# Summing the squares of the FFN norms on VectorE before one TensorE matmul

## What was changed

In the FFN norms the square on ScalarE is done as two halves of four feature blocks. A new step `sum` on VectorE adds the eight bf16 blocks of squares: three adds of two blocks (1024 elements a partition) into an fp32 tile, and one add of 512 elements that leaves a bf16 block. `stat` is then one matmul over that block. `sum` and `stat` are separate steps of the chain, so that each norm takes one more up step. The norms of the mixers are as before.

```diff
@@ ffn_order
     def pre(ji):
         for sb in range(2):
             n = k.norm("ht", (ji, sb))
+            k.SUMMED.add(n)
             yield ("sq", n, "x", (ji, sb))
+            yield None
+            yield ("sum", n)
             yield None
             yield ("stat", n)
             yield None
@@
     def post(ji):
         for sb in range(2):
             n = k.norm("post", (("f", ji, sb), 7))
+            k.SUMMED.add(n)
             yield ("sq", n, "y", (ji, sb))
+            yield None
+            yield ("sum", n)
             yield None
             yield ("stat", n)
             yield None
@@
+def act_square_halves(k, n, src):
+
+    if n >= 2 and n - 2 in k.SUMMED:
+        k.act.wait_ge(*k.s("sqsum")(n - 2))
+    for half in range(2):
+        kcs = slice(4 * half, 4 * half + 4)
+        k.nc.scalar.activation(out=k.SQ[n % 2][:, kcs, :], in_=src[:, kcs, :],
+                               func=AF.Square).then_inc(*k.s("sqh").inc((n, half)))
+
+
+def dve_square_sum(k, n):
+
+    dve, add = k.dve, k.nc.vector.tensor_tensor
+    sq, two, sig = k.SQ[n % 2], k.SQ2, k.s("sqadd")
+    dve.wait_ge(*k.s("sqh")((n, 0)))
+    if n - 1 in k.SUMMED:
+        dve.wait_ge(*k.s("sqsum")(n - 1))
+    add(out=two[:, :, :], in0=sq[:, 0:2, :], in1=sq[:, 2:4, :], op=ALU.add).then_inc(*sig.inc((n, 0)))
+    dve.wait_ge(*k.s("sqh")((n, 1)))
+    dve.wait_ge(*sig((n, 0)))
+    add(out=two[:, :, :], in0=two[:, :, :], in1=sq[:, 4:6, :], op=ALU.add).then_inc(*sig.inc((n, 1)))
+    dve.wait_ge(*sig((n, 1)))
+    add(out=two[:, :, :], in0=two[:, :, :], in1=sq[:, 6:8, :], op=ALU.add).then_inc(*sig.inc((n, 2)))
+    dve.wait_ge(*sig((n, 2)))
+    if n - 2 in k.SUMMED:
+        dve.wait_ge(*k.s("stat")(n - 2))
+    add(out=k.SQS[n % 2][:, :], in0=two[:, 0, :], in1=two[:, 1, :], op=ALU.add).then_inc(*k.s("sqsum").inc(n))
+
+
+def pe_stat_summed(k, n):
+    k.pe.wait_ge(*k.s("sqsum")(n))
+    if n >= 2:
+        k.pe.wait_ge(*k.s("std")(n - 2))
+    k.nc.tensor.matmul(k.PS[6 + n % 2][:, :], lhsT=k.ones_m[:, :], rhs=k.SQS[n % 2][:, :], start=True,
+                       stop=True).then_inc(*k.s("stat").inc(n))
@@ pe_ffn
         if st[0] == "stat":
-            pe_stat(k, st[1])
+            pe_stat_summed(k, st[1])
@@ act_ffn (the same for k.YT)
-                act_square(k, n, k.XT[:, :, tok:tok + 512])
+                act_square_halves(k, n, k.XT[:, :, tok:tok + 512])
@@ dve_ffn
-        if st[0] == "ht":
+        if st[0] == "sum":
+            dve_square_sum(k, st[1])
+        elif st[0] == "ht":
@@ home
         k.SG = [t("SG", [128, 512]) for _ in range(2)]
+        k.SQ2 = t("SQ2", [128, 2, 512])
+        k.SQS = [t("SQS", [128, 512], BF16) for _ in range(2)]
```

More of the change, by code:

```diff
@@ L264, in act_ffn @@
                     act.wait_ge(*k.s("xadd")((ji - 2, sb, 3)))
-                act_square(k, n, k.XT[:, :, tok:tok + 512])
+                act_square_halves(k, n, k.XT[:, :, tok:tok + 512])
             else:
                 act.wait_ge(*k.s("ysum")(down_index(ji, 1, 7, sb)))
-                act_square(k, n, k.YT[:, :, sb * 512:(sb + 1) * 512])
+                act_square_halves(k, n, k.YT[:, :, sb * 512:(sb + 1) * 512])
         elif st[0] == "std":
@@ L1719, in __init__ @@
         self.RSTD_USE, self.AN_USE, self.SHARED_BANK = [], [], {}
+        self.SUMMED = set()
         self.n_tiles = 0
```

## The computation

```python
def rmsnorm(x, g):
    xf = x.astype(jnp.float32)
    y = xf * lax.rsqrt(jnp.mean(xf * xf, axis=-1, keepdims=True) + NORM_EPS)
    return (y * g.astype(jnp.float32)).astype(x.dtype)

def swiglu(x, w_in, w_out):
    gate, up = jnp.split(x @ w_in, 2, axis=-1)
    return (jax.nn.silu(gate) * up) @ w_out

def macaron_layer(x, mixer, ...):
    x = x + FFN_HALF * rmsnorm(swiglu(rmsnorm(x, ffn1_pre_g), ffn1_w_in, ffn1_w_out), ffn1_post_g)
    x = x + rmsnorm(mixer(rmsnorm(x, mix_pre_g)), mix_post_g)
    x = x + FFN_HALF * rmsnorm(swiglu(rmsnorm(x, ffn2_pre_g), ffn2_w_in, ffn2_w_out), ffn2_post_g)
    return x
```

## Baseline

| quantity | value |
|---|---|
| lowest of two timed runs | 3912.59 us |
| profiled execution, its own time | 3908.77 us |
| profiled execution, span of the slowest core | 3907.7 us |
| PE (TensorE matmul) busy | 3243.1 us (83%), 22640 instructions |
| DVE (VectorE) busy | 1703.3 us (44%), 2714 instructions |
| ACT (ScalarE) busy | 1772.7 us (45%), 2223 instructions |
| norm matmuls, FFN part (L174, `ps<-SQ,ones_m`) | 256, 77.8 us busy |

### Its profile

One profiled execution on the slowest core, in us unless ns is written; L12 is line 12 of the kernel. 1 busy time (PEld: TensorE's weight loads), 2 busy tenths in 40 slices (PEclk: granted clock), 3 DMA queues, 4 the chain that ended last, 5 costly groups with the idle time before them and its releaser, 6 DMA issues.

```text
span 3907.7 us, 61956 instructions; the slowest of 8 cores (3896.7 to 3907.7 us)
## 1 busy us (share of the span) xinstructions
PE 3243.1 (83%) x22640; PEld 1486.7 (38%) x22640; DVE 1703.3 (44%) x2714; ACT 1772.7 (45%) x2223; POOL 517.7 (13%) x663
## 2 busy tenths in 40 slices
PE   6999955477776699999999977789788766499997
PEld 2444422155554244444444433334233211144443
DVE  2123165466764422322324133566666665412413
ACT  2313146566553423231332214578899999313221
POOL 0000012243442000000000000120200100010000
PEclk9999977688876899999999988989999999799998
DMA  6446450000003134344444425445222200144643
GB/s 136 74 77 117 73 105 6 9 3 3 3 3 83 38 61 84 69 76 74 70 74 83 74 41 106 88 80 102 59 53 64 44 33 12 30 72 76 121 75 84
DMA packets 109014, 247.36 MB, mean 63 GB/s; under 512 B 28208, under 2 KB 34864, under 8 KB 108720
## 3 DMA queue, kind: packets, MB, share of 16 engines
q0 software_dynamic: 58336, 180.38, 28.0%
q1 hardware_dynamic: 50384, 63.02, 5.2%
HBM read 398.55 MB, written 25.17 MB: 108 GB/s over the span
## 4 chain that ended last, share of the span: by engine, by line
PE 68%; ACT 10%; DVE 10%; issue 8%; DMA 2%; POOL 1%; DVEq 0%; SPq 0%; ACTq 0%; POOLq 0%
PE ps L229 16%; PE ps L234 15%; PE ps L249 15%; PE ps L962 3%; ACT ATT L1072 3%; ACT E L1054 2%; PE ps L1356 2%; PE ps L174 2%; PE ps L1388 2%; PE ps L953 2%; DVE ACC L1159 2%; PE ps L704 1%; PE ps L1007 1%; PE ps L970 1%; PE ps L999 1%
## 5 line engine op out<-in xcount | busy, mean ns | idle before, releaser
L313 DVE TENSOR_TENSOR ACTT<-SG,ps 128x512 bf16<-128x512 f32 x352 | 242.1, 688 | 1157.9 <-PE ps L234 1095.3
L276 ACT ACTIVATE SG<-ps 128x512 f32<-128x512 f32 x352 | 210.0, 597 | 1069.4 <-PE ps L229 1069.2
L229 PE MATMUL ps<-HT,WIN 128*128 128x512 bf16 x2816 | 670.5, 381 | 10.3 <-DVE HT L300 10.3
L234 PE MATMUL ps<-HT,WIN 128*128 128x512 bf16 x2816 | 666.1, 379 | 0.0
L249 PE MATMUL ps<-ACTT,WOUT 128*128 128x512 bf16 x2816 | 610.4, 379 | 0.0
L229 PEld LDWEIGHTS ps<-HT,WIN 128*128 128x128 bf16 x2816 | 276.6, 98 | 347.3 <-issue 18.8
L234 PEld LDWEIGHTS ps<-HT,WIN 128*128 128x128 bf16 x2816 | 276.0, 98 | 333.7 <-issue 2.6
L249 PEld LDWEIGHTS ps<-ACTT,WOUT 128*128 128x128 bf16 x2816 | 275.5, 98 | 332.3 <-issue 0.3
L1072 ACT ACTIVATE ATT<-ps 128x1024 bf16<-128x1024 f32 (+1 forms) x288 | 277.7, 964 | 82.3 <-PE ps L1007 82.2
L1064 ACT ACTIVATE SP<-E 128x1024 bf16<-128x1024 f32 (+1 forms) x288 | 290.5, 1009 | 41.5 <-ACT E L1054 2.1
L1054 ACT ACTIVATE E<-ps 128x1024 f32<-128x1024 f32 (+1 forms) x288 | 279.2, 970 | 44.5 <-PE ps L990 44.5
(11 more groups left out here) (241 smaller groups left out, 3821.9 us busy)
## 6 DMA issues: line engine op xcount, KB each, us to landing
WIN<-l_ffn_w_in POOLq DMA_DIRECT2D x176, 512.0 KB, 5.2
WOUT<-l_ffn_w_out POOLq DMA_DIRECT2D x128, 352.0 KB, 5.8
WQ<-l_w_qk POOLq DMA_DIRECT2D x32, 512.0 KB, 5.4
XT<-xT SPq DMA_DIRECT2D x32, 256.0 KB, 11.7
xt_spill<-XT SPq DMA_DIRECT2D x32, 256.0 KB, 2.5
XT<-xt_spill SPq DMA_DIRECT2D x32, 256.0 KB, 7.2
WQ<-l_w_v POOLq DMA_DIRECT2D x16, 512.0 KB, 5.7
WOS<-l_w_out POOLq DMA_DIRECT2D x32, 256.0 KB, 3.9
```

The costliest lines, as they stand in the source:

```text
L229: m = mm(k.PS[i % 2][:, :], lhsT=win[:, kc, 0:128], rhs=ht[:, kc, cols], start=(kc == 0), stop=(kc == 7))
L234: m = mm(k.PS[2 + i % 2][:, :], lhsT=win[:, kc, 128:256], rhs=ht[:, kc, cols], start=(kc == 0), stop=(kc == 7))
L276: nc.scalar.activation(out=k.SG[i % 2][:, :], in_=k.PS[i % 2][:, :], func=AF.Silu).then_inc(*k.s("silu").inc(i))
L313: nc.vector.tensor_tensor(out=k.ACTT[:, jj, sb * 512:(sb + 1) * 512], in0=k.SG[i % 2][:, :], in1=k.PS[2 + i % 2][:, :], op=ALU.mult).then_ ...
```

## On the chip

Change in run time: +1.7%.

The changed kernel is slower: its ratio to the kernel before is 1.0169, with a 95% interval of 1.0149 to 1.0189, so 66 us over the 3909.74 to 3912.59 us of before: it took 3975.32 to 3980.45 us. These times, and all that follow, leave out the many executions of either kernel in which a die ran at a lower clock (with them the median of the 13 timed runs is 4067.4 us), and since the profiled execution of the changed kernel is one of them, it is read from core 0, on the other die. The span of core 0 was 3967.8 us, against 3907.7 us before.

A forecast was written before the change was run, and what follows sets the result against it. TensorE was taken to bound the FFN segments during up steps, the norm chain with VectorE full where norms are drained. Losses of 10, 21, 9 and about 2 us sum to 42 us: 3951 us, 8 in 10 between 3910 and 3985.

The forecast's parts named there:

- the norms behind up steps: 20 of 32 FFN norms: TensorE waits for the sum, 2.2 us in place of 1.73, 0.5 us lost each, 10 us.
- wait 2.0 us: In norms behind up steps, the sum is ready at 5.5 us, TensorE wants it at 3.46 us.
- The adds were put at 4.5 us: VectorE's sum per norm: three passes of 1024 elements at 1.27 us and one of 512 at 0.69 us.
- The segment ends and starts: Drained norms at three ends and three starts, where sums wait behind VectorE's scaling: 21 us and 9 us.
- 2 us for the rest: Remainder of the forecast loss, about 2 us, with no place in the kernel given.
- the second norm at an end: Second post-norm's sum stands behind the first's scaling: 4.5 us plus about 2.5 us matmul and root open, 7 us.
- 3 us at a start: Second pre-norm's sum waits for 5.39 us of scaling on VectorE: about 3 us at each of three starts.
- The two ways out named beforehand: Strongest ways to miss the forecast: not slower, at 3912 us, or over 2% slower, at 3993 us.
- the adds run at twice the speed: First or all VectorE adds: TensorE no longer waits, gains 1.5 us on 20 norms, 3912 us; no own chance given.
- the adds make the gated products late: VectorE's backlog delays the products, 2 us more per norm: 3993 us; slower by over 2% was given 10%.

## Looking back

### Why the prediction was off in size

Of the 32 FFN norms, 20 run behind up steps (a step is sixteen matmuls on TensorE, 3.46 us) and 12, the first and last of a segment, are drained with nothing to hide them. Forecast were 3951 us, 42 us over before; measured were 66 us over (a ratio of 1.0169). Of the 24 us between, 20 lie in the norms behind up steps and 4 in the drained ones. The main cause of the loss is the place of the single matmul in TensorE's order: it stood one up step behind the start of the sum, and the sum on VectorE is ready 5.6 us after TensorE has begun that step (294.02 to 299.64 in the trace). With the matmul one step later the kernel took 1.0004 times the time of before in place of 1.0169, 65 us less.

- **The step that failed: the norms behind up steps, forecast at 0.5 us each, 10 us in all.** With the norms at the segment ends put back as they were, the other 20 cost 30 us, 1.5 us each: the mechanism was right, the size three times too small. A part is the wait itself. The forecast let TensorE wait 2.0 us; it stood 2.28 us on average on core 0 ((223.1 - 177.6) / 20 in the idle totals of the changed kernel and of the one with a later matmul), and from the start of the group of eight before the sum to the matmul of the sum it took 4.14 us (295.75 to 299.89 in one such norm) where a group takes 1.73. The adds were put at 4.5 us, the sum of their own times; with the handoff between dependent ones they took 4.74 us, and TensorE began 0.25 us after the last. That makes 2.41 lost, and 0.22 for the one matmul, less the 1.73 of the eight: 0.9 us a norm, 18 us.
- **The term that was missing from it: a standing TensorE loses its clock.** The forecast priced the wait at its length. In the changed kernel the matmuls ran slower behind 4 to 6 of the 20 waits of a core (granted clock 0.66 over 5 us), 6 to 9 us per core on cores 0 to 3. With the norms at the segment ends as before it was 2 to 9 of them on each of the 8 cores, and 13 us on the slowest core; with the 18 us that is 31 us, where 30 were measured. With ten matmuls, results unused, put into each of these waits the clock stayed at 1.00 and the kernel took 3963 to 3967 us in place of 3975 to 3980.
- **The segment ends and starts, forecast at 30 us, and 2 us for the rest: held.** With only the 12 drained norms as before the kernel was 36 us shorter, and 34 us shorter where the other wait was gone too. Forecast were 7 us for the second norm at an end: VectorE's sum and its wait behind it were 7.7 us there, and the end of f3 as a whole 8.8 us longer. Forecast were 3 us at a start, without a working: at the start of f3 the time from the first square to the second sub-block's matmuls grew by 4.4 us, from 23.6 to 28.0 us. The other two ends and starts were not taken apart.
- **The gain that was sought was there.** Eight matmuls made one are worth 1.5 us on TensorE; with the later matmul and the old form at the edges the kernel ran at 0.9918 of before, 32 us shorter for 20 norms.
- **The two ways out named beforehand did not happen.** One was that the adds run at twice the speed: the first, which reads bf16, took 1220 ns like the fp32 ones (1225 ns), so the wait did not vanish. The other was that the adds make the gated products late, at 2 us more per norm: they were late (about 1.8 us with the later matmul), but held up no matmul, so no loss came from them.

### What to carry to other kernels

Work moved from a full engine to a half idle one is free only if its consumer stands far enough behind it in the full engine's order: divide the latency of the moved work, with its handoffs, by the step of the bound engine and round up. Here one step (3.46 us) was too little for 5.6 us, two were enough, and the difference was 65 us (one and two steps are all that was tried). A wait costs more than its length where the clock falls behind it: here the length came to 18 us, less what the seven matmuls saved, and the lower clock behind some of the waits to 13 us more on the slowest core. Where no other work hides the chain, as in drained prologues and tails, look at which engine is full there. Here it was VectorE, and the four adds cost more than the eight matmuls that they replaced, on a TensorE that stood idle anyway.

### What the runs showed of the hardware

- A wait of TensorE of only 2.3 us, between dense matmuls, was followed by a granted clock of 0.66 over 5 us in some cases and of 1.00 in others; 20 of 80 such waits on four cores had slower matmuls behind them, each 1.4 to 1.7 us in all, and none of the 80 whose wait was filled with matmuls.
- Dependent adds on VectorE, each with a semaphore wait on the one before, have a handoff: in the norms behind up steps each began 0.10 to 0.17 us after the one before it had ended. The product behind them, which doesn't depend on them, began 0.08 us before the last add had ended (299.56 against 299.64).
